# Second block: projection in another order with the delta rule's preparation woven in, and Gram products issued alternately from the two halves of the rows

### Which function is being tuned?

```python
mod = silu(c) @ w_ada + b_ada                       # shift, scale, gate, twice
h = modulate(rms_norm(x, norm_mix), shift1, scale1)
g_q, g_k, g_v, g_z, g_a, g_b, s_q, s_k, s_v = split(h @ w_in)
# gated delta rule
q, k, v = split(silu(causal_conv(concat(g_q, g_k, g_v), conv_w)))   # 4 taps
q = l2_norm(q) * 64 ** -0.5;  k = l2_norm(k)        # by head
g = -exp(a_log) * softplus(g_a + dt_bias);  beta = sigmoid(g_b)
G = cumsum(g);  decay = where(lower, exp(G_t - G_s), 0)
m = where(strict, (k * beta) @ k.T * decay, 0)      # Gram product of k and k*beta
t = solve(eye + m, eye)                             # done in the kernel by levels
attn = (q @ k.T) * decay                            # Gram product of q and k
u, w = t @ (v * beta), t @ (k * beta * exp(G))
# state passed from chunk to chunk, o = (q*exp(G)) @ state + attn @ v_new
gdn_out = rms_norm(o, out_norm) * silu(g_z)
# then window attention on s_q, s_k, s_v, output product, gate1, experts, gate2
```

### What was edited?

The gates are spread within the projection; the norm starts on ScalarE as soon as the last layer's norm is done, and the first block of the projection waits for each quarter of the features. The three barriers before the delta rule and the one ahead of the list are gone. The projection runs q, k, v, then a and b, the window's q, its k and v, and z; between its chunks stand the steps of the preparation that stood behind it. The buffers of the preparation move from `hi_ring` to `room`. Heads are turned in pairs, with the heads of round 0 on partitions 0 to 63 and those of round 1 on 64 to 127, and one round of turns and copies serves both. All spreads of the decay come first; then 16 products of k and k*beta, and 16 of k and q, alternate between the two halves of the rows and write to different banks. The computation of the angles, and z's Silu, come later.

```diff
+            if self.l == LAYERS - 1:
+                load_second(pool)
+                delta.load(pool)
...
     class Modulation:
 
-        done, spread = sem("mod_done"), sem("mod_spread")
+        spread = sem("mod_spread")
+        SPREAD, COPIED = 1, 2
 
         def pe(self, pe):
-            pe.wait_ge(self.done, 1)
             for g in range(2):
                 for k in range(KT):
                     ins = pe.matmul(ps[:, 2 * g + k // 4, (k % 4) * P:(k % 4 + 1) * P], mod[:, 2 + 3 * g, k:k + 1].to_broadcast([P, P]), ident,
...
             ins.then_inc(self.spread, 1)
 
         def act(self, act):
-            act.wait_ge(self.spread, 1)
-            for g in range(2):
-                nc.scalar.copy(gates2[:, g, :], ps[:, 2 * g:2 * g + 2, :].rearrange("p a b -> p (a b)"))
+            act.wait_ge(self.spread, self.SPREAD)
+            nc.scalar.copy(gates2.rearrange("p a b -> p (a b)"), ps[:, 0:4, :].rearrange("p a b -> p (a b)")).then_inc(self.spread, 1)
 
         def dve(self, dve):
             V = nc.vector
+            dve.drain()
             V.tensor_tensor(mod_flat, mod_flat, cols2[:, KT:7 * KT], ALU.add)
             dve.drain()
-            dve.sem_inc(self.done, 1)
             for g in range(2):
                 V.scalar_tensor_tensor(out=scales[:, g, :], in0=mod[:, 1 + 3 * g, :], scalar=1.0, in1=cols2[:, (7 + g) * KT:(8 + g) * KT],
                                        op0=ALU.add, op1=ALU.mult)
+
+    modulation = Modulation()
...
                 self.add_gated(dve, 0)
-            if self.g:
                 dve.sem_inc(self.added, 1)
+            else:
+                modulation.dve(dve)
             dve.wait_ge(self.squared, self.g + 1)
...
             if self.g:
                 act.wait_ge(self.added, 1)
+            else:
+                act.wait_ge(pieces.summed, pieces.gaps)
+                act.wait_ge(ln_done, 4 * 3 * LAYERS)
             for t in range(TT):
                 ins = nc.scalar.activation(self.h.rearrange("p k n -> p (k n)")[:, t * D:(t + 1) * D], x[:, t, :], ACT.Square, accum_out=small[:, t:t + 1])
...
+        kT, kbT, qT = (view(hi_ring, 1024 * n, 8, P) for n in range(3))
+        qgT, wT = view(room, 15360, 4, P), view(room, 14336, 4, P)
+        e, mT, aT = ([view(room, 6144 + 2048 * n + 1024 * e, 8, P) for e in range(2)] for n in range(3))
...
         def load(self, pool):
             pool.dma_start(self.raw, A["conv_w_2"].rearrange("z j (c p) -> (z j c) p", p=P)).then_inc(self.par, 16)
-            nc.gpsimd.memset(xbc[:, :, 0:CONV - 1], 0.0)
 
         def pool(self, pool):
+            nc.gpsimd.memset(xbc[:, :, 0:CONV - 1], 0.0).then_inc(self.pad, 1)
+            pool.wait_ge(self.act_step, self.TOKEN0)
+            self.multiply(nc.gpsimd, self.vb, self.v_, self.tab[:, 2, 0, :], 0)
             pool.wait_ge(pow_asked, power(1))
             nc.gpsimd.tensor_tensor(self.rs_, self.ss, const("minus_half")[:, 0:32], ALU.pow).then_inc(pow_done, 1)
-            pool.wait_ge(self.dve_step, self.UNIT)
-            self.multiples(nc.gpsimd, ((self.vb, self.v_, 2), (self.kg, self.k_, 4), (self.kd, self.k_, 5)))
-            pool.drain()
-            pool.sem_inc(self.scaled2, 1)
+            self.multiply(nc.gpsimd, self.vb, self.v_, self.tab[:, 2, 1, :], 1)
+            pool.wait_ge(self.dve_step, self.UNIT_K)
+            self.multiply(nc.gpsimd, self.kg, self.k_, self.tab[:, 4, 1, :], 1)
+            self.multiply(nc.gpsimd, self.kd, self.k_, self.tab[:, 5, 0, :], 0).then_inc(self.scaled2, 1)
             pool.wait_ge(pow_asked, power(2))
             nc.gpsimd.tensor_tensor(self.rs_[:, 0:16], self.ss[:, 0:16], const("minus_half")[:, 0:16], ALU.pow).then_inc(pow_done, 1)
 
...
+        def pe_heads(self, pe):
+            pe.wait_ge(modulation.spread, modulation.COPIED)
+            for n, (src, step) in enumerate(((self.k_, self.UNIT_K), (self.kb, self.BETA_K), (self.q_, self.UNIT_Q))):
+                pe.wait_ge(self.dve_step, step)
+                for t, h in self.heads:
+                    ins = pe.transpose(ps[:, 2 * n + t, h * P:(h + 1) * P], self.both(src, t, h), ident)
                 ins.then_inc(self.split, 1)
-            for e in range(2):
-                pe.wait_ge(self.splitT, 4)
-                if e:
-                    pe.wait_ge(self.mats, 1)
-                for t, h in heads:
-                    s, cols = 4 * t + h, slice(h * P, (h + 1) * P)
-                    pe.matmul(ps[:, t, cols], self.tab[:, 0, t, 4 * e + h:4 * e + h + 1].to_broadcast([P, P]), const("upto"), start=True, stop=True)
-                    pe.matmul(ps[:, 2 + t, cols], self.kT[e][:, s, :], self.kbT[e][:, s, :], start=True, stop=True)
-                    ins = pe.matmul(ps[:, 4 + t, cols], self.kT[e][:, s, :], self.qT[e][:, s, :], start=True, stop=True)
-                ins.then_inc(self.gram, 1)
-            pe.wait_ge(self.mats, 2)
+            pe.wait_ge(self.dve_step, self.DECAYED_Q)
+            for h in range(4):
+                ins = pe.transpose(ps[:, 6, h * P:(h + 1) * P], self.both(self.qg, 1, h), ident)
+            ins.then_inc(self.split, 1)
+
+        def pe_spread(self, pe, e):
+            for t, h in self.heads:
+                ins = pe.matmul(ps[:, self.SPREAD_BANK[e] + t, h * P:(h + 1) * P], self.tab[:, 0, t, 2 * h + e:2 * h + e + 1].to_broadcast([P, P]),
+                                const("upto"), start=True, stop=True)
+            ins.then_inc(self.gram, 1)
+
+        def pe_gram(self, pe, banks, other):
+            for t, h in self.heads:
+                s = 4 * t + h
+                for e in range(2):
+                    ins = pe.matmul(ps[:, banks[e] + t, h * P:(h + 1) * P], self.rows(self.kT, e)[:, s, :], self.rows(other, e)[:, s, :], start=True, stop=True)
+            ins.then_inc(self.gram, 1)
+
+        def pe(self, pe):
+            self.pe_heads(pe)
+            pe.wait_ge(self.splitT, 4)
+            self.pe_spread(pe, 0)
+            self.pe_spread(pe, 1)
+            self.pe_gram(pe, self.KK_BANK, self.kbT)
+            pe.wait_ge(self.seg, 2)
+            self.pe_gram(pe, self.QK_BANK, self.qT)
+            heads = self.heads
...
+        def act_token(self, act):
+            act.wait_ge(self.turned, 1)
+            nc.scalar.copy(self.tok[:, 0, :], ps[:, 0:3, :].rearrange("p a b -> p (a b)")).then_inc(self.act_step, 1)
+            act.drain()
+            nc.scalar.activation(self.sq[:, 0, :], self.tok[:, 0, 0:2 * G2W], ACT.Square).then_inc(self.act_step, 1)
...
+        def dve_token(self, dve):
+            V = nc.vector
+            dve.wait_ge(self.turned, 2)
+            V.tensor_copy(self.tok[:, 1, :], ps[:, 3:6, :].rearrange("p a b -> p (a b)")).then_inc(self.dve_step, 1)
+            dve.drain()
+            qk = self.tok[:, 1, 0:2 * G2W]
+            V.tensor_tensor(self.sq[:, 1, :], qk, qk, ALU.mult)
+            dve.drain()
+            dve.wait_ge(self.act_step, self.SQUARED)
+            V.tensor_reduce(self.ss, self.sq.rearrange("p t (h d) -> p (t h) d", d=HD2), AX.X, ALU.add)
             dve.drain()
             V.tensor_scalar(self.ss, self.ss, RMS_EPS, None, ALU.add).then_inc(pow_asked, 1)
+
+        def dve_units(self, dve):
+            V = nc.vector
             dve.wait_ge(self.act_step, self.EXPS)
             V.tensor_tensor(self.tab[:, 4], self.tab[:, 2], self.tab[:, 3], ALU.mult)
             dve.wait_ge(pow_done, power(1))
             r2 = self.rs_.rearrange("p (t h) -> p t h", t=TT)
             V.tensor_scalar(r2[:, :, 0:H2], r2[:, :, 0:H2], HD2 ** -0.5, None, ALU.mult)
-            dve.drain()
             for t in range(TT):
...
+                ins = self.multiply(V, self.k_, self.k_, r2[:, t, H2:], t)
+            ins.then_inc(self.dve_step, 1)
+            dve.drain()
+            for t in range(TT):
+                ins = self.multiply(V, self.kb, self.k_, self.tab[:, 2, t, :], t)
+            ins.then_inc(self.dve_step, 1)
+            for t in range(TT):
+                ins = self.multiply(V, self.q_, self.q_, r2[:, t, 0:H2], t)
+            ins.then_inc(self.dve_step, 1)
+            dve.drain()
+            self.multiply(V, self.qg, self.q_, self.tab[:, 3, 1, :], 1).then_inc(self.dve_step, 1)
+
+        def dve(self, dve):
+            V = nc.vector
             big = lambda b: ps[:, b:b + 2, :].rearrange("p a (h n) -> p (a h) n", n=P)
-            for e in range(2):
-                dve.wait_ge(self.split, e + 1)
-                V.tensor_copy(self.kbT[e], big(2)[0:HD2])
-                V.tensor_copy(self.qT[e], big(4)[0:HD2]).then_inc(self.splitT, 1)
+            dve.wait_ge(self.split, self.SPLIT_KB)
+            V.tensor_copy(self.kbT, big(2)).then_inc(self.splitT, 1)
+            dve.wait_ge(self.split, self.SPLIT_Q)
+            V.tensor_copy(self.qT, big(4)).then_inc(self.splitT, 1)
+            window.angles(dve)
             lev = consts[:, CONSTS["level1"][0]:CONSTS["level1"][0] + LEVELS * P].rearrange("p (v n) -> p v n", n=P)
             dve.wait_ge(self.scaled2, 1)
```

(201 more changed lines are left out.)

160 lines of the change are left out of this document (53 added, 107 removed).

### Where does the old version spend its time?

How to read it: one execution, slowest core, us unless ns; L and a number is a source line. 1 busy time by engine, 2 the same in 40 slices (tenths; PEclk the granted TensorE clock), 3 DMA queues, 4 the chain that set the end, 5 groups by cost and what they waited for, 6 DMA issues and landing times.

```text
span 2630.0 us, 32548 instructions
## 1 busy us (share of the span) xinstructions
PE 2347.2 (89%) x11932; PEld 1980.7 (75%) x11932; DVE 1687.9 (64%) x2159; ACT 1157.9 (44%) x1664; POOL 353.5 (13%) x143
## 2 busy tenths in 40 slices
PE   8998998899899899899988998997936857899999
PEld 6887887678688788778776886886835845887877
DVE  5765664578667567666646776774443634557997
ACT  4444453554344344445435544443331003545885
POOL 3521000000034145110000001450120000000000
PEclk9999998999899999999988998998866967799999
DMA  8765542245477567554423455773400000557997
GB/s 296 234 212 155 158 130 88 90 142 169 144 246 234 159 223 237 180 173 144 124 78 96 145 182 157 239 232 119 134 16 0 0 1 6 173 187 236 356 360 240
DMA packets 320163, 426.92 MB, mean 162 GB/s; under 512 B 28192, under 2 KB 220080, under 8 KB 319904
## 3 DMA queue, kind: packets, MB, share of 16 engines
q1 hardware_dynamic: 315904, 412.45, 49.3%
q0 software_dynamic: 4016, 12.73, 1.7%
q10 hardware_dynamic: 112, 0.04, 0.0%
HBM read 424.06 MB, written 1.05 MB: 162 GB/s over the span
## 4 chain that ended last, share of the span: by engine, by line
PE 67%; issue 13%; DVE 7%; ACT 5%; POOL 2%; DVEq 2%; POOLq 2%; DMA 1%; PEld 1%; ACTq 0%; PEldq 0%; SPq 0%
PE ps L264 16%; PE ps L266 15%; PE ps L265 15%; PE ps L511 7%; PE ps L3019 4%; ACT hi L247 2%; DVE lo L251 2%; PE ps L297 1%; POOLq L682 1%; POOL room L683 1%; PE ps L1053 1%; ACT room L929 1%; DVE room L1138 1%; DVEq L1095 1%; PE ps L502 0%
## 5 line engine op out<-in xcount | busy, mean ns | idle before, releaser
L251 DVE TENSOR_TENSOR lo<-raw,hi 128x1024 fp32r<-128x1024 f32 x737 | 1013.7, 1391 | 628.2 <-ACT hi L247 622.6
L247 ACT CAST hi<-raw 128x1024 fp32r<-128x1024 f32 x737 | 769.2, 1048 | 877.6 <-PE ps L266 708.5
L264 PE MATMUL ps<-hi,xT_hi 128*128 128x512 f32 (+2 forms) x1440 | 574.1, 399 | 4.9 <-issue 4.9
L266 PE MATMUL ps<-hi,xT_lo 128*128 128x512 f32 (+2 forms) x1440 | 561.9, 390 | 0.0
L265 PE MATMUL ps<-lo,xT_hi 128*128 128x512 f32 (+2 forms) x1440 | 561.3, 390 | 0.0
L264 PEld LDWEIGHTS ps<-hi,xT_hi 128*128 128x128 f32 x1440 | 278.5, 193 | 57.9 <-issue 6.5
L266 PEld LDWEIGHTS ps<-hi,xT_lo 128*128 128x128 f32 x1440 | 277.5, 193 | 56.9
L265 PEld LDWEIGHTS ps<-lo,xT_hi 128*128 128x128 f32 x1440 | 278.7, 194 | 51.7
L264 PE MATMUL ps<-xT_hi,hi 128*128 128x256 f32 x544 | 162.3, 298 | 3.2 <-DVEq L1937 3.2
L681 POOL TENSOR_SCALAR room<-room,vecs 128x1536 f32<-128x1536 f32 x28 | 131.7, 4703 | 242.3 <-DMA room<-in_w_ada 242.3
L265 PE MATMUL ps<-xT_lo,hi 128*128 128x256 f32 x544 | 156.7, 288 | 0.0
(11 more groups left out here) (530 smaller groups left out, 3413.4 us busy)
## 6 DMA issues: line engine op xcount, KB each, us to landing
raw<-in_w_mix_in SPq DMA_DIRECT2D x368, 256.0 KB, 2.9
raw<-in_ffn_w_in SPq DMA_DIRECT2D x352, 256.0 KB, 3.4
raw<-in_ffn_w_out SPq DMA_DIRECT2D x176, 256.0 KB, 2.9
raw<-in_w_gate SPq DMA_DIRECT2D x128, 256.0 KB, 4.9
raw<-in_w_up SPq DMA_DIRECT2D x128, 256.0 KB, 5.8
raw<-in_w_down SPq DMA_DIRECT2D x128, 256.0 KB, 5.5
room<-in_w_ada SPq DMA_DIRECT2D x32, 768.0 KB, 6.5
raw<-in_w_branch SPq DMA_DIRECT2D x96, 256.0 KB, 3.0
```

Source lines behind the costliest of these rows:

```text
L247: nc.scalar.copy(hi[c.hi_slot][:, 0:c.cols], raw[c.slot][:, 0:c.cols]).then_inc(rounded, 1)
L251: nc.vector.tensor_tensor(lo[c.slot][:, 0:c.cols], raw[c.slot][:, 0:c.cols], hi[c.hi_slot][:, 0:c.cols], ALU.subtract).then_inc(split, 1)
L264: pe.matmul(out, a[0], b[0], start=start, stop=False)
L266: return pe.matmul(out, a[1], b[0], start=False, stop=stop)
```

### What were the times without the change?

| what | value |
|---|---|
| median of 3 runs | 2632.07 us |
| profiled execution | 2631.82 us, span 2630.0 us |
| busy share PE, DVE, ACT, POOL | 89%, 64%, 44%, 13% |
| chain that ended last | PE 67%, issue 13%, DVE 7%, ACT 5% |

### Faster or slower?

Faster: a run takes 3.2% less time than it did.

The changed kernel takes 2549.02 us (median of 4 runs, 2548.32 to 2551.76) against 2633.85 us before (4 runs beside it): 84.8 us less, ratio 0.9682 with a 95% interval of 0.9664 to 0.9700. The profiled execution of the changed kernel spans 2547.5 us; the one before spans 2630.0.

The account below looks back on a forecast made before the run. The prediction took a chain of hand-overs, no single engine, as the bound. Gains of 11 (entry), 37 (preparation), 5 (heads) and 24 (Gram) sum to 77 us; allowing for waits, 2558 us, 8 times in 10 between 2538 and 2580.

Parts of the forecast that it names:

- the entry: Between last norm and first projection product: without the gates' spreading, copy and barrier, starting on the first feature quarter, 11 us gained.
- preparation: From projection end to the split into heads: 49 us shrink to turns, spreading and 3 us of waits, 37 gained.
- heads: Head turns and copies, 1969.8 to 1980.7: one round over full rows should take 6 us, 5 gained.
- the Gram term: From the split to the last masked level: 46.6 us become 22 with products issued once, 24 gained.
- What TensorE had to add inside the projection: Within the projection: token turns (5.0 us), the gates' spreading (5.2 us) and some 3 us of waits.
- The fear that TensorE's waits in program order stall the projection: In the projection: preparation stalls it the full 49 us, entry gain lost, no Gram gain from sharing; about 2640 us.
- The two further ones: In the Gram products: row halves working at once and a TensorE that has not idled give part of the 24 us.

### Why was the prediction right, and where it was off?

Its direction and its time (2558 us forecast, 2549.02 measured, within 2538 to 2580) held, and so did its main mechanism, a chain of hand-overs taken off the path. Of its terms the entry held, preparation and heads held taken together, and the Gram term was too small.

- **The main cause.** 84.8 us were gained because two chains of hand-overs, which had TensorE idle or at half clock, were taken off the path. Weaving the preparation of the delta rule into the projection is worth 28.1 us: with every step of it put back behind the projection the kernel took 2577.15 us. The new order of the Gram products is worth 29.0 us: with two rounds put back in the woven kernel (VectorE finishes one half of the heads before TensorE starts the products of the other) it took 2577.98 us. With both undone it took 2611.49 us. The kernel before takes 22.7 us more than that, 20.2 between the two profiled executions: by their traces 11.2 us for the earlier entry, 6.9 for a preparation that is shorter even where it is not woven, 4.7 for the single round of heads and 1.9 in the Gram stretch, less about 4.6 us elsewhere. No run undoes these four one by one.
- **The entry** was put at 11 us: the gates' spread, its copy and a barrier leave the way between the norm and the first product, and the products start on the first quarter of the features. It went from 18.7 to 7.5 us, 11.2 gained.
- **Preparation and heads** were put at 37 and 5 us. By the traces they gave 32.5 and 8.4, 40.9 instead of 42. The mark between them was read wrongly: the prediction let the heads begin at 1969.8 us, where GpSimd's last multiply ends in the chain of waits, but TensorE's timeline has them begin at 1967.96, released by VectorE. On the prediction's own mark the two gave 34.3 and 6.6. Its 37 is also a slip: 49 us less the 13 that it lists for TensorE's additions are 36. What TensorE had to add inside the projection was sized rightly in sum and wrongly in its parts: the token turn and the spreading, counted at 5.0 and 5.2 us from rows at clocks of 0.53 and 0.72, took 3.0 and 3.7 us at 1.00, while the waits were 6.2 us instead of 3.
- **The fear that TensorE's waits in program order stall the projection** by the whole preparation did not come true: the later chunks (the window's q, k and v, and z) covered all but 6.2 us of waits.
- **The Gram stretch is the term that was mis-sized** (from the last copy of turned heads to the first T, VectorE's first matrix of the triangular solve): 24 us forecast, 32.2 measured (49.3 to 17.1 us). To the mark that the prediction used, the last masked level, 46.6 us became 14.9 and not 22. The first reason named for it, products issued once with segments and masks running beside them, held. The two further ones did not. The two halves of the rows do work at once (16 products in 2.06 us instead of 3.50), but with the halves in series the kernel took 2548.79 us, the same, since VectorE sets the pace and TensorE only waited longer. Nor is a TensorE that has not idled needed: with nothing woven the clock was mostly at 0.50 from the preparation's end through the heads, was back at 1.00 when the spreads started, and the stretch was 17.1 us all the same. What one pass would take at half clock throughout no run shows.
- **What made the Gram stretch short** is the order. With the old order and nothing woven it is 47.4 us. Full clock in the first batch takes it to 42.5. Keeping the products of one sort together (spreads, k with k*beta, k with q), so that TensorE does not alternate between 128 and 64 rows, takes it to 35.7. One pass, in which VectorE's segments (its subtractions on the decay), masks and matrices run beside the products, takes it to 17.1. The last step, 18.6 us, is the largest. In two rounds TensorE waits 7.1 us for VectorE between the batches, and the second runs at half clock: 24 products took 15.1 us instead of 8.5 in alternation, 10.9 instead of 5.8 in batches of one sort. In one pass its waits are 1.7 us at most and the clock stays at 1.00 until the first T. One pass alone is not enough: with spreads and Gram products alternating in one pass the stretch was 25.3 us and the kernel took 2558.00 us.
- The expectation, written before the run, that two rounds at full clock would cost 17 us (they cost 29.0) failed at the same place: it took for granted that a TensorE at full clock in the first batch would still be so in the second.

### What carries over to other kernels?

Look for the engine that the chain hands to next before making a product faster: once one pass had made VectorE the pace, working on both row halves at once gained nothing, while one pass in place of two rounds gained 18.6 us. Issue small products of one shape in a row, all that the next engine needs first ahead of the rest, and let the next engine's work on one half run beside the products of the other. A preparation chain can hide in a projection if the blocks that it needs come first and blocks that nothing needs soon come last; the price here was 6.2 us of waits.

### What was not expected of the hardware?

- In the two woven variants with two rounds the clock fell from 1.00 to 0.50 within a wait of 7.1 us, and 10.9 to 15.1 us of products with no idle time in the busy rows did not bring it back. With nothing woven, head turns from 1952.87 us on did, at about 1960.0. Why the one did and the other did not stays open.
- The clock also fell without such a wait. With nothing woven and two rounds it fell at about 1962.4 us, in the midst of alternating products that had run without a pause since 1959.98, where products in batches of one sort kept it at 1.00. In one pass with alternation it fell within a wait of 2.25 us, while waits of 1.60 to 1.68 us in the changed kernel did not lower it. So the alternation may have a share in the clock, beside its direct price; no run settles it.
- Each change between products over 128 and over 64 rows cost about 0.19 us at full clock, nearly as much as a product of 128 columns itself (0.22 to 0.24).
- The times of stages that no edit of the variants touched moved too. From the gated sum of the second block to the first rank copy of the experts the changed kernel and the one with the halves in series took 82.3 us, the kernel before 87.2 and the other five variants 86.6 to 87.0. The first 14 us had a clock of 0.62 in the changed kernel and of 0.50 in the one with two rounds. From the first T to the gated sum the changed kernel and the variants took 198.9 to 205.2 us. So each price above carries a few us from elsewhere: undoing the rounds cost 29.0 us while the Gram stretch itself grew by 25.5. Why the clock differs there stays open.
